# Moving the final row scaling of a hybrid decoder step from VectorE to GpSimd

## What was changed

The scaling by the root and by the row of weights, one VectorE instruction, is done by GpSimd, right behind the root, as two instructions. VectorE's wait for the weights goes to GpSimd too.

```diff
@@ names of semaphores
-                 "y_mean", "y_rnorm", "y_done")
+                 "y_mean", "y_rnorm", "y_scaled", "y_done")
@@ GpSimd, root(p)
                 pool.tensor_tensor(y_r[0:n, :], y_r[0:n, :], keep["minus_half"][0:n, 0:1], ALU.pow).then_inc(
                     S["y_rnorm"], 1)
+                if p < 0:
+                    pool.wait_ge(S["fin_loaded"], 16)
+                pool.wait_ge(S["y_rnorm"], p + 2)
+                pool.wait_ge(S["y_added"], 2 * (p + 2))
+                pool.tensor_scalar(y[0:n, :], y[0:n, :], y_r[0:n, :], None, ALU.mult).then_inc(S["y_scaled"], 1)
+                pool.wait_ge(S["y_scaled"], p + 2)
+                pool.tensor_tensor(y[0:n, :], y[0:n, :], fin[0:n, :], ALU.mult).then_inc(S["y_done"], 1)
@@ VectorE
-            def scale_out(p):
-                n = y_rows(p)
-                dve.wait_ge(S["y_rnorm"], p + 2)
-                dve.wait_ge(S["y_added"], 2 * (p + 2))
-                dve.scalar_tensor_tensor(out=y[0:n, :], in0=y[0:n, :], scalar=y_r[0:n, :], in1=fin[0:n, :],
-                                         op0=ALU.mult, op1=ALU.mult).then_inc(S["y_done"], 1)
-
             dve.wait_ge(S["table_made"], 2 + BISECT + NT)
-            dve.wait_ge(S["fin_loaded"], 16)
...
-                    if i == 7 and st >= 0:
-                        scale_out(st - 1)
```

## The program it belongs to

```python
def _rmsnorm(x, g):
    xf = x.astype(jnp.float32)
    y = xf * lax.rsqrt(jnp.mean(xf * xf, axis=-1, keepdims=True) + RMS_EPS)
    return (y * g.astype(jnp.float32)).astype(x.dtype)

def _merge(x, att_o, z_a, gdn_o, z_g, gdn_norm_g, w_out):
    ...
    return x + mixed @ w_out

y_prompt = _rmsnorm(hp, norm_final)
y_sample = _rmsnorm(hs, norm_final)
```

## The kernel as it stood

| what | us |
|---|---|
| time, median of 3 runs (lowest, highest) | 3498.87 (3490.72, 3502.37) |
| profiled execution, its own time | 3491.74 |
| its span in the trace | 3490.0 |
| busy TensorE (matmul), VectorE, ScalarE, GpSimd | 2812.3, 1915.3, 1252.6, 414.2 |
| between 2140 and 3490 us: TensorE, VectorE, ScalarE, GpSimd | 1035.9, 1075.2, 929.1, 125.4 |
| between 3000 and 3200 us: the same | 158.3, 175.0, 154.8, 12.3 |
| between 3300 and 3400 us: the same | 79.0, 47.5, 72.9, 11.8 |

### One profiled run, no edit

The page is one execution under the profiler, slowest core; times in us unless marked ns, Lnnn a source line. Parts: engine busy times, 40 slices in busy tenths (PEclk is TensorE's granted clock), DMA queues, the critical chain, the costliest instruction groups (busy, mean ns, idle before and its releaser), DMA issues. The chain is left out here.

```text
span 3490.0 us, 40553 instructions
## 1 busy us (share of the span) xinstructions
PE 2812.3 (81%) x15273; PEld 1855.5 (53%) x15273; DVE 1915.3 (55%) x3303; ACT 1252.6 (36%) x2102; POOL 414.2 (12%) x518
## 2 busy tenths in 40 slices
PE   6997999999998994777777358787777777877778
PEld 3443445554445453777777344455555555555555
DVE  3330112235545305555555328889897888989842
ACT  0000001221110012222222005776768576786863
POOL 0001000000004101134323101110000000000000
PEclk9998999999998997999999657898988888998889
DMA  3104222321131211011110146654433332222223
GB/s 94 58 33 110 91 91 97 103 73 42 55 109 20 85 43 53 10 31 49 43 31 20 44 94 164 162 138 123 122 85 85 80 88 76 79 67 64 79 67 106
DMA packets 259777, 267.33 MB, mean 77 GB/s; under 512 B 41075, under 2 KB 200499, under 8 KB 252398
## 3 DMA queue, kind: packets, MB, share of 16 engines
q1 hardware_dynamic: 247206, 239.06, 24.5%
q0 software_dynamic: 3840, 18.94, 1.7%
q10 hardware_dynamic: 8544, 6.83, 0.6%
HBM read 200.79 MB, written 63.98 MB: 76 GB/s over the span
## 5 line engine op out<-in xcount | busy, mean ns | idle before, releaser
L781 PE MATMUL ps_f<-hT,w_blk 128*128 128x512 f32 x1792 | 816.0, 605 | 19.9 <-DMA w_blk<-in_w_in 19.9
L781 PEld LDWEIGHTS ps_f<-hT,w_blk 128*128 128x128 f32 x1792 | 330.5, 191 | 395.9 <-issue 371.4
L2088 PE MATMUL ps_a<-kidxT,qi_tile 128*128 128x512 f32 (+3 forms) x1216 | 347.5, 426 | 120.1 <-DVE row_max L2383 76.0
L2199 ACT ACTIVATE relu<-ps_a 128x1024 f32<-128x1024 f32 (+5 forms) x352 | 276.3, 812 | 398.7 <-PE ps_a L2088 269.0
L2088 PEld LDWEIGHTS ps_a<-kidxT,qi_tile 128*128 128x128 f32 x1216 | 246.6, 219 | 202.3 <-DVE row_max L2383 95.0
L2306 DVE SCALAR_TENSOR_TENSOR score<-relu,val,score 128x1024 f32<-128x1024 f32 (+5 forms) x330 | 331.1, 1033 | 41.6 <-ACT relu L2199 33.7
L2111 PE MATMUL ps_a<-ident,logit 128*128 128x128 f32 x1088 | 168.3, 300 | 123.2 <-ACT relu L2199 58.0
L2312 DVE TENSOR_SCALAR_CACHE_REDUCE hit_dve<-score,mids 128x384 bf16<-128x384 f32 (+6 forms) x182 | 255.2, 1402 | 0.3
L2102 PE MATMUL ps_a<-keyT,q_tile 128*128 128x512 f32 (+3 forms) x640 | 207.4, 454 | 59.3 <-ACT probT L2228 33.3
L2208 ACT ACTIVATE hit_act<-score,mids 128x512 bf16<-128x512 f32 (+6 forms) x182 | 247.1, 1358 | 18.5 <-DVE half_delta L2357 17.5
L2383 DVE CUSTOM_DVE_ANT_0 logit<-ps_a,mask_bias 128x1024 f32<-128x1024 f32 (+7 forms) x192 | 170.9, 910 | 143.1 <-PE ps_a L2102 136.9
(11 more groups left out here) (434 smaller groups left out, 4202.8 us busy)
## 6 DMA issues: line engine op xcount, KB each, us to landing
w_out_blk<-in_w_out SPq DMA_DIRECT2D x272, 128.0 KB, 2.8
w_out_blk<-in_w_out SPq DMA_DIRECT2D x136, 256.0 KB, 3.0
featT<-out_stage SPq DMA_DIRECT2D x28, 1024.0 KB
qi_tile<-featT SPq DMA_DIRECT2D x56, 256.0 KB, 4.6
qi_tile<-feat_low SPq DMA_DIRECT2D x56, 256.0 KB, 5.4
w_blk<-in_w_in SPq DMA_DIRECT2D x24, 512.0 KB
feat_low<-raw SPq DMA_DIRECT2D x12, 1024.0 KB, 8.4
qkv_in<-featT SPq DMA_DIRECT2D x16, 768.0 KB
```

The costliest lines, as they stand in the source:

```text
L781: last = pe.matmul(ps[:, n, :], w_blk[:, u, b, :], hT[:, b, cols(n)], start=(b == 0), stop=(b == KB - 1))
L2088: last = pe.matmul(ps[:, c - c0:e - c0], qi[:, part, h, :], keep["kidxT"][:, c:e], start=part == 0, stop=part == 1)
L2199: act.activation(relu[k % 2][:, 0:c1 - c0], ps_a[place["i", t, h, n] % 3][:, 0:c1 - c0], ACT.Relu).then_inc(S["relu_done"], 1)
```

## A guess before measuring

VectorE was taken to set the pace where the change acts. From 3498.9 us, -11.6 (scoring steps), -2 (last three steps) and +2.6 (end) sum to -11 us: 3488 us predicted, between 3472 and 3501.

## Timing with the edit

New time over old: 1.0030, so close to no change.

| | kernel before | changed kernel |
|---|---|---|
| time, median of 22 runs each (us) | 3493.72 | 3503.18 |
| lowest to highest | 3484.79 to 3506.74 | 3494.11 to 3511.33 |
| profiled execution: its time, its span | 3491.74, 3490.0 | 3498.55, 3496.8 |
| busy VectorE, whole execution | 1915.3 | 1913.1 |
| busy GpSimd, whole execution | 414.2 | 505.4 |

The ratio is 1.0030 with a 95% interval of 1.0023 to 1.0038: the kernel became slower by 10.5 us (8.0 to 13.3). The three runs known ahead of the prediction had a median of 3498.87 us; 22 runs put the kernel before at 3493.72.

What follows compares the result with a forecast made beforehand.

Steps and rivals of the forecast that it cites:

- the end: Last scaling with the store behind it: 1.3 us become about 3.9 us on GpSimd, plus 2.6 us.
- the scalings on VectorE lay on the path: Near the end of a typical step, scoring, scaling of y and peak search follow without gap; 1.28 us per scaling.
- thirteen scoring steps: Steps that still score a tile: 13 x 1.28 = 16.6 us of scalings, 70% counted, 11.6 us less.
- the last three: Three steps after the scoring ones, bound by TensorE and ScalarE: 2 us less for scalings and waits together.
- GpSimd's two passes take 3.8 us: Two passes over 128x1024 per step on GpSimd, 3.8 us the pair, from its nearest row of 1.90 us.
- the passes fit in, because GpSimd is nearly idle: Behind the pair in GpSimd's queue, the next head's bias sum is needed only after more than 5 us.
- The way to the other side: SBUF contention or doubled passes: bias sums 1 us late at 16 boundaries, 6 us at end, about 3507 us; slower: 0.07.

## Afterwards

### Why the prediction missed: VectorE and GpSimd held each other up

The forecast was 3488 us, about 11 us less than 3498.87. The kernel became 10.5 us slower (8.0 to 13.3) instead, 3503.18 us against 3493.72. The main cause: GpSimd's two passes over the rows of y held VectorE's remaining instructions up for 17.9 us in sum, more than the change took off the path, and in the trace they made the end 4.0 us longer.

**That the scalings on VectorE lay on the path** was right. With the scaling left out altogether the kernel took 3475.35 us, 14.7 us less than before (10.1 to 19.2). The forecast had counted 11.6 us for thirteen scoring steps and 2 us for the last three. The end alone brought 1.3 us of the 14.7. Part of the gain may be TensorE's clock: its mean granted share was 0.910 in that profiled execution and 0.906 in that of the kernel before. In the last two steps, 3.8 us shorter there, it was 0.93 and 0.95 instead of 0.91 and 0.85, and a kernel with these scalings off VectorE but the lower pair of clocks was no shorter in them (107.9 us against 107.4).

**That GpSimd's two passes take 3.8 us** was too low. It was taken from an instruction of the same size that took 1.90 us. They measured 2.85 and 2.34 us undisturbed, 5.2 together, so the end grew by 4.0 us instead of 2.6. The Trainium skill, "GPSIMD Engine Reference", section "3.1 Elementwise — side-by-side cycle accounting", gives 4497 ns for a `tensor_tensor` add of 2048 columns; half of it, an estimate of 2.2 us, is near the 2.34 us of the second pass. Its section "4.1 Engine selection" calls one-input work roughly line-rate; the first pass, one tensor times one number a row, took 2.85 us for 1024 columns, and the measurement decides.

**That the passes fit in, because GpSimd is nearly idle** was the step that failed. It asked only whether GpSimd's next work would come late, and not what VectorE does meanwhile. Two runs tell these apart. With VectorE's scaling kept and the two passes added on a spare tile, the kernel took 28.6 us more (23.4 to 33.9) and VectorE's instructions were 20.1 us longer. With five memsets in their place, which keep GpSimd busy for 4.99 us a step and read nothing, it took 5.6 us more (1.7 to 9.4) and VectorE's instructions were 3.5 us longer. So the queue behind the passes explains about 5.6 us at most, and most of the cost is that both engines read SBUF at once.

**The sum with the measured terms.** In the traces it closes. The changed kernel's span is 24.0 us longer than that of the kernel without any scaling (3496.8 and 3472.8 us). VectorE's instructions are 17.9 us longer, and the end is 11.2 us instead of 5.8, +5.4 us; that makes 23.3 us. From the timed removal, -14.7 + 17.9 + 5.4 = +8.6 us, within the measured 8.0 to 13.3. This takes every stretched microsecond as lying on the path, and that is not shown. Between the first and the last tile the run with the passes on a spare tile lost 24 us for 20.1 us of stretch, and with that run's timed 28.6 us in place of the 17.9 the sum would be 19.3 us, above the interval. So that contention outweighs the gain is shown; that the terms meet the total this closely is partly luck.

**The way to the other side** in the forecast did name contention for SBUF, with 3507 us if it came, and the kernel took 3503.18. But its price was put on GpSimd's bias sums, 1 us late at each of 16 boundaries, and on 6 us for the end. The cost fell on VectorE's own instructions, so that the two numbers are close is luck. The forecast gave a slower kernel a chance of 0.07 and no row for the contention. Yet the trace of the kernel before held several. GpSimd already spread the norms there, and VectorE's update of the bisection bound beside it, which takes 0.22 us otherwise, took 1.45:

```profile
2198.39 1.45 DVE L2315 SCALAR_TENSOR_TENSOR mids<-pred,delta,mids 128x1 f32<-128x1 f32 x1
...
2203.31 0.22 DVE L2315 SCALAR_TENSOR_TENSOR mids<-pred,delta,mids 128x1 f32<-128x1 f32 x1
```

GpSimd's spreading, in the same trace, began and ended around the long one; both end at 2199.8 us:

```profile
2197.93 1.90 POOL L2048 TENSOR_TENSOR rsum_diag<-ident,prob_rsum 128x1024 f32<-128x1024 f32 x1
```

What stays open: a kernel with GpSimd scaling all tiles but the last had its end 4.0 us shorter in the trace and was still 18.2 us (11.5 to 24.8) above the kernel before. The 4.0 us are shown in the trace, not in the timed total. What part TensorE's clock has in the timed differences is open too: executions of the kernel before ran from 3486.74 us at a mean granted clock of 0.907 of full speed to 3505.22 us at 0.902, and no run holds it fixed.

### What to carry to other kernels

Work moved from a bound VectorE to an idle GpSimd isn't paid for by GpSimd's idle time: sum what VectorE's two-input instructions and short scalar-form instructions will lose while GpSimd reads, as well as what VectorE gains. Before such a move, look in the trace for a GpSimd instruction that already overlaps VectorE, and compare the same VectorE instruction with and without it. A busy time that falls by less than the work taken away is the sign of it afterwards.

### What the runs showed of the hardware

Which VectorE instructions GpSimd held up depended on their form. With the changed kernel's passes beside them, the bisection's count with accumulated output (one input, up to 128x1920), the reductions and the logits read from PSUM kept their times to 0.03 us. Those with two SBUF inputs (weighted sum, causal add, bound update) were held, and so was a `tensor_scalar` over 128x26, from 0.24 to 2.19 us. The Trainium skill, "SBUF — State Buffer", section "Who interferes with whom", names both kinds, and the trace agrees in kind.

How long the hold lasted depended on both instructions. The second pass held VectorE until it ended. The first pass, 2.85 us long, let VectorE's two-input instructions go after about 1.1 us. Here are VectorE and GpSimd near 2968 us in the changed kernel:

```profile
2968.18 0.75 DVE L2322 SCALAR_TENSOR_TENSOR mids<-pred,delta,mids 128x1 f32<-128x1 f32 x1
2968.97 2.21 DVE L2313 SCALAR_TENSOR_TENSOR score<-relu,val,score 128x1024 f32<-128x1024 f32 x2
```

```profile
2967.81 2.85 POOL L2064 TENSOR_SCALAR y_tile<-y_tile,y_rnorm 128x1024 f32<-128x1024 f32 x1
2970.75 2.68 POOL L2066 TENSOR_TENSOR y_tile<-y_tile,norm_final_row 128x1024 f32<-128x1024 f32 x1
```

The bound update ends at 2968.93, 1.1 us after the pass began, and the two sums then run at full speed beside it until 2970.66. Four bound updates that met a first pass within 0.8 us of its start ended 1.11 to 1.13 us after it began. The Trainium skill, "SBUF — State Buffer", section "SBUF: two separate sides", says that the one that starts first gets the shared port pair for the whole instruction; toward two-input instructions this form did not, and the measurement decides. Toward a `tensor_scalar` over 128x26 it did: here one, 0.18 us otherwise, lasts until the first pass ends at 2321.55.

```profile
2320.70 0.89 DVE L2364 TENSOR_SCALAR half_delta<-delta 128x26 f32<-128x26 f32 x1
```

```profile
2318.35 3.20 POOL L2064 TENSOR_SCALAR y_tile<-y_tile,y_rnorm 128x1024 f32<-128x1024 f32 x1
```

A pass over 8 rows took as long as one over 128 (2.85 and 2.33 us against 2.85 and 2.34). GpSimd's memset, which reads nothing, took 0.95 us for 128x1024, and beside it a 128x26 `tensor_scalar` of VectorE still grew from 0.24 to 0.83 us, while weighted sums with two inputs did not change.
